# End of attention in a diffusion layer: casts of the layer input on ScalarE, and four output-gate weight tiles split ahead of the value products

## Chip, cores and metric

One core of a Trainium2 chip runs the whole kernel. The metric is the device time of one execution in microseconds (us); the runs of the kernel before have a median of 1772.09 us. The engines are called PE (TensorE), DVE (VectorE), ACT (ScalarE), POOL (GpSimd) and SP (SyncE). PE's weight loads are PEld.

## The reference, cut to what matters

One layer of a diffusion backbone: 512 latent tokens and 256 context tokens of 1024 channels go through a combined input projection into three mixers (pooling, mLSTM, SSD), a gated merge, and a mixture of 32 experts. The change lies at the end of the mLSTM, which the kernel computes as attention over all tokens, and at the start of its output gate:

```python
def mlstm_out(h, o, norm_g):
    hn = h * lax.rsqrt(jnp.mean(h * h, axis=-1, keepdims=True) + EPS)
    hn = hn.reshape(b, l, D_MLSTM) * norm_g.astype(F32)
    return (jax.nn.sigmoid(o.astype(F32)) * hn).astype(o.dtype)
```

Here `h` is, for 4 heads of 256 channels and for both directions, the sum over keys of (exponential weight x score) x value, divided by max(|denominator|, exp(-m)). `o` is the normed layer input times 1024 columns of `w_in`.

## The kernel before

**Split products.** Most projections run as three products of halves: an operand is cast to fp32r (the high half), and the low half is the operand less its high half. `tile_w3` (line 871) sums weight-high x input-high, weight-high x input-low and weight-low x input-high in one bank; a tile of 128 output channels takes 24 matmuls. The weight tiles come in chunks of 2 MB through a ring of two (`ring`, loaded by SP); DVE casts a tile into one of four slots of `w_high` (`high_weights`, line 1530), and POOL subtracts in place in the ring (`low_weights`, line 563, which waits on `w_hi`). `high_operand` (line 1534) and `low_operand` (line 570) do the same for the layer input `hT`: eight tiles of 128x512 into `h_high1` and `hT_low`. `h_high1` lies where the keys `kT` were, so it can be filled only when the last score matmul is done.

**Attention.** Scores come head by head: `score(h)` (line 934) makes six key tiles of 128x512 on PE, `copy_scores` on ACT (line 1346) takes them out of the banks, `exps(h, d)` on ACT (lines 1357, 1362, 1363) makes the exponential weights of one direction from a row `mrow` spread over the partitions and from masked diagonals, `weights(h, d)` on DVE (line 1709) multiplies them by the scores, `weigh(h, d)` on PE (line 947) multiplies by the values, and `outputs(h, d)` on DVE (lines 1718 to 1725) divides and adds into `hsum`. A value product of one head and direction has four query tiles, in three banks (4, 6, 7) by turns: the fourth query tile waits until DVE has taken the first one out (`av_read`).

**What sets the order.** Every engine runs its own program in order, and the engines meet by semaphores. On PE the order is score(0), then for each head weigh(h, 0), score(h + 1), weigh(h, 1), then the eight output-gate tiles "o", which wait for all eight low halves of the input (`op_lo`) and for the low half of each weight tile (`w_lo`). On DVE the order is line 1699 (which waits for three exponentials of ACT), then for each head weights(h, 0), outputs(h - 1, 1), weights(h, 1), outputs(h, 0). In the last head the eight casts of the input and the first four weight casts of "o" stand between weights(3, 1) and outputs(3, 0). On POOL the order is: the DMA that writes `m_scr`, a wait for the last matmul by v, then for each head a DMA that spreads a row of `m_scr` over the partitions (line 637) and two masks (line 644), then the eight subtracts of the input and the subtracts of the "o" weights. ACT's `exps(h, d)` waits for that DMA and that mask. After the last exponentials ACT waits for all 32 outputs, and then squares `hsum` (line 1377).

Of the kernel before, what the change touches and what calls it, by code (L numbers as in the profile page):

```python
# [8 lines left out]
KT = D // P  # L9
# [5 lines left out]
HEADS = 4  # L15
# [38 lines left out]
def build(nc, x, c, ctx_in, c_ctx, w_ada, b_ada, g_norm_mix, g_norm_ffn, w_in, pool_w, pool_scale,  # L54
# [6 lines left out]
    ACT = mybir.ActivationFunctionType  # L61
# [24 lines left out]
    for n, (name, _) in enumerate(chunks):  # L86
        first_chunk.setdefault(name, n)
# [32 lines left out]
    place = {(name, i): g for g, (name, i, e) in enumerate(items)}  # L120
# [23 lines left out]
    def unit_end(u):  # L144

        name, m = units[u]
        return place[(name, 2 * m + 1 if name in ("k", "B", "x") else m)] + 1
# [27 lines left out]
    with es:  # L175
# [3 lines left out]
        def sem(name):  # L179
            return es.enter_context(nc.semaphore(name))  # L180
# [42 lines left out]
        def halves(name, at, *dims):  # L223
            at_pad = nc.sbuf_tensor(f"before_{name}", [P, at], f32) if at else ExitStack()
            with at_pad, nc.sbuf_tensor(name, [P, *dims], mybir.dt.float32r) as t:
                return t[tuple([slice(None)] * (1 + len(dims)))]
# [11 lines left out]
        h_high1 = halves("h_high1", R0, KT, T)  # L238
# [17 lines left out]
        def area(at, *dims):  # L256
            n = 1
            for d in dims:
                n *= d
            ap = arena[:, at:at + n]  # L260
            if len(dims) == 2:
                ap = ap.rearrange("p (a b) -> p a b", a=dims[0])
            if len(dims) == 3:
                ap = ap.rearrange("p (a b c) -> p a b c", a=dims[0], b=dims[1])
            return ap

        ring = [area(CH * s, KT, 512) for s in range(NW)]
        hT = area(12288, KT, T)
# [157 lines left out]
        gemm_done = sem("gemm_done")  # L426
# [29 lines left out]
        w_hi, w_lo, op_hi, op_lo, h_back = sem("w_hi"), sem("w_lo"), sem("op_hi"), sem("op_lo"), sem("h_back")  # L456
# [13 lines left out]
        def arrived(eng, n):  # L470

            eng.wait_ge(chunk_in[n % NW], 16 * (n // NW + 1))
# [26 lines left out]
        def raw_tile(u, of=ring):  # L499

            name, m = units[u]
            return of[(first_chunk[name] + m // 4) % NW][:, :, P * (m % 4):P * (m % 4) + P]
# [3 lines left out]
                    [(mlstm_conv_w[0].rearrange("j n -> (j n)"), 64), (mlstm_conv_b[0], 16)],  # L506
                    [(ssd_conv_w[0].rearrange("j n -> (j n)"), 64), (ssd_conv_b[0], 16)]]
        n_rows = [sum(n for _, n in part) for part in VEC_ROWS]
        n_vec = sum(len(part) for part in VEC_ROWS)
        V_BADA, V_C, V_GMIX, V_GFFN, V_PS, V_MG, V_SG, V_GF = 0, 48, 64, 72, 80, 88, 96, 104  # L510
# [43 lines left out]
        def _(pool):  # L554
# [3 lines left out]
            def low_weights(name, lo, hi):  # L558

                for m in range(lo, hi):  # L560
                    u = unit_no[(name, m)]
                    pool.wait_ge(w_hi, u + 1)
                    g.tensor_tensor(raw_tile(u, ring_low), raw_tile(u), w_high[u % NHI].bitcast(f32), ALU.subtract).then_inc(w_lo, 1)  # L563

            def low_operand(n, whole, low, high, lo=0, hi=KT):

                for m in range(lo, hi):
                    pool.wait_ge(op_hi, 8 * n + m + 1)
                    whole_m, low_m, high_m = (ap[m] if isinstance(ap, list) else ap[:, m, :] for ap in (whole, low, high))
                    g.tensor_tensor(low_m, whole_m, high_m.bitcast(f32), ALU.subtract).then_inc(op_lo, 1)  # L570
# [58 lines left out]
            pool.wait_ge(mx_ok, 1)  # L629
            pool.dma_start(m_scr, mx[0:HEADS, :, TC:]).then_inc(m_out, 16)  # L630
            pool.wait_ge(m_out, 16)
            pool.wait_ge(gemm_done, place[("v", 11)] + 1)
            for h in range(HEADS):
                if h >= 2:
# [9 lines left out]
                    g.tensor_tensor(diag[d], mrow[h % 2][:, d, :].rearrange("p (i t) -> p i t", i=NC_LAT),  # L644
                                    mask[:, None, :].to_broadcast([P, NC_LAT, P]), ALU.add).then_inc(diag_ok, 1)
            low_operand(0, hT, hT_low, h_high1)
            low_weights("o", 0, 8)
            low_weights("mg1", 0, 4)
            low_operand(1, br1, br1_low, br1_high)
            low_weights("mg1", 4, 8)  # L650
# [566 lines left out]
        def _(act):  # L1217
            link = linker(act, alink)
            A = nc.scalar.activation
# [128 lines left out]
            def exps(h, d):  # L1348
                u = 2 * h + d
                act.wait_ge(m_bc[h % 2], 16 * (h // 2 + 1))  # L1350
                act.wait_ge(diag_ok, u + 1)
                if u >= 2:
                    act.wait_ge(av_done, NC_LAT * (u - 1))
                for cc in range(NC_ALL):
                    bias = bkey[:, cc, 4 * d + h:4 * d + h + 1]
                    if cc < NC_CTX:
                        A(attn[u % 2][:, cc, :], mrow[h % 2][:, d, :], ACT.Exp, scale=-1.0, bias=bias).then_inc(wexp, 1)
                        continue
                    j = cc - NC_CTX
                    lo, hi = ((j + 1) * P, T) if d == 0 else (0, j * P)  # L1360
                    if hi > lo:
                        A(attn[u % 2][:, cc, lo:hi], mrow[h % 2][:, d, lo:hi], ACT.Exp, scale=-1.0, bias=bias)
                    A(attn[u % 2][:, cc, P * j:P * j + P], diag[d][:, j, :], ACT.Exp, scale=-1.0, bias=bias
                      ).then_inc(wexp, 1)
# [4 lines left out]
            for h in range(1, HEADS):  # L1369
                copy_scores(h)  # L1370
                exps(h, 0)
                exps(h, 1)

            act.wait_ge(av_read, 32)
            for h in range(HEADS):
                for i in range(NC_LAT):
# [138 lines left out]
        def _(dve):  # L1515
# [8 lines left out]
            def high_weights(name, m):  # L1524

                u = unit_no[(name, m)]
                arrived(dve, first_chunk[name] + m // 4)
                if u >= NHI:
                    dve.wait_ge(gemm_done, unit_end(u - NHI))
                v.tensor_copy(w_high[u % NHI], raw_tile(u)).then_inc(w_hi, 1)  # L1530

            def high_operand(high, whole, m):
                whole_m, high_m = (ap[m] if isinstance(ap, list) else ap[:, m, :] for ap in (whole, high))
                v.tensor_copy(high_m, whole_m).then_inc(op_hi, 1)
# [167 lines left out]
            def weights(h, d):  # L1702
                u = 2 * h + d
                for cc in range(NC_ALL):
                    j = cc - NC_CTX
                    dve.wait_ge(wexp, 6 * u + cc + 1)
                    dve.wait_ge(act_read, read_no[place[("S", NC_ALL * h + cc)]][1])
                    lo, hi = (0, T) if cc < NC_CTX else ((j * P, T) if d == 0 else (0, (j + 1) * P))
                    v.tensor_tensor(attn[u % 2][:, cc, lo:hi], attn[u % 2][:, cc, lo:hi], scores[:, cc, lo:hi],
                                    ALU.mult).then_inc(wmul, 1)  # L1710

            def outputs(h, d):
                u = 2 * h + d
                for i in range(NC_LAT):
                    n = NC_LAT * u + i
                    b = bank[(4, 6, 7)[n % 3]]
                    dve.wait_ge(av_done, n + 1)
                    link(v.tensor_scalar(den[:, 0:1], b[:, HD:HD + 1], -1.0, em[:, i, 4 * d + h:4 * d + h + 1],
                                         ALU.mult, ALU.max))
                    link(v.tensor_tensor(den[:, 0:1], den[:, 0:1], b[:, HD:HD + 1], ALU.max))  # L1720
                    link(v.reciprocal(den[:, 1:2], den[:, 0:1]))
                    if d == 0:
                        v.tensor_scalar(hsum[:, h, i, :], b[:, 0:HD], den[:, 1:2], None, ALU.mult).then_inc(av_read, 1)  # L1723
                    else:
                        v.scalar_tensor_tensor(hsum[:, h, i, :], b[:, 0:HD], den[:, 1:2], hsum[:, h, i, :],
                                               ALU.mult, ALU.add).then_inc(av_read, 1)

            dve.wait_ge(em_ok, 1)
            for h in range(HEADS):
                weights(h, 0)  # L1730
                if h >= 1:
                    outputs(h - 1, 1)
                weights(h, 1)
                if h == HEADS - 1:
                    dve.wait_ge(gemm_done, place[("S", 6 * HEADS - 1)] + 1)
                    for m in range(KT):
                        high_operand(h_high1, hT, m)
                    for m in range(4):
                        high_weights("o", m)
                outputs(h, 0)  # L1740
            outputs(HEADS - 1, 1)

# [162 lines left out]
            for m in range(KT):  # L1905
# [20 lines left out]
                o = rows(pooled[:, m, :])  # L1926
# [201 lines left out]
```

## Time and profile before

| what | us |
|---|---|
| median of three runs (lowest, highest) | 1772.09 (1771.64, 1774.39) |
| profiled execution, its own time | 1770.64 |
| its span | 1768.9 |
| PE busy, share of the span | 1563.8, 88% |
| DVE, ACT, POOL busy | 860.5, 412.9, 471.3 |
| mean granted clock of PE | 0.94 |

Times within the trace count from the start of the span; the profiled execution takes 1.7 us more than its span. Busy time of an engine that others don't wait for costs nothing, so the rows below are read for who waits for whom. The stretch that the change touches goes from about 266 us (the last matmul by v) to about 401 us (the first matmul of the output gate). The granted clock is a share of 2.4 GHz: 1.00 is 2.4 GHz, 0.50 is 1.2 GHz.

### The profile page before, as it was taken

The numbers are of one execution on the slowest core, as the hardware profiler recorded it, in microseconds if no ns is written. First come the engines' busy times: TensorE is split into PE (matmuls) and PEld (weight loads), VectorE is DVE, ScalarE is ACT, GpSimd is POOL, SyncE is SP. The second block draws the span as 40 slices with busy tenths as digits, with TensorE's granted clock in tenths as the row PEclk, the third lists the DMA queues.
The fourth block names the chain that finished last, engine by engine and source line by source line (L and its number), as shares of the span: only waits on it lengthen the run. The fifth ranks groups of instructions, "written<-read, shape, count | busy, mean of one in ns | idle before, by whom it ended". The sixth has DMA issues, their size and how long they took to land.

```text
span 1768.9 us, 25056 instructions
## 1 busy us (share of the span) xinstructions
PE 1563.8 (88%) x9881; PEld 1047.6 (59%) x9882; DVE 860.5 (49%) x1270; ACT 412.9 (23%) x815; POOL 471.3 (27%) x314
## 2 busy tenths in 40 slices
PE   4999998959999998879699999864999999999990
PEld 2688445648788785555578778743444444444440
DVE  2898303573446675437736945335333333323335
ACT  2422104313002124631200110024222222222221
POOL 2332201143643314334545555503000000000002
PEclk9999999979999998889889999986999999999995
DMA  9212512001221213338023412550899999999964
GB/s 324 89 48 95 143 48 84 12 1 48 95 96 56 89 48 143 143 118 310 1 95 119 143 48 96 194 143 1 343 430 429 428 430 428 428 431 428 428 256 172
DMA packets 66941, 329.95 MB, mean 187 GB/s; under 512 B 3868, under 2 KB 4236, under 8 KB 53824
## 3 DMA queue, kind: packets, MB, share of 16 engines
q1 hardware_dynamic: 58320, 292.56, 41.9%
q0 software_dynamic: 5504, 27.76, 4.5%
q10 hardware_dynamic: 3056, 8.79, 1.3%
q8 instruction: 41, 0.67, 0.2%
q14 instruction: 20, 0.16, 0.0%
HBM read 311.98 MB, written 17.13 MB: 186 GB/s over the span
## 4 chain that ended last, share of the span: by engine, by line
PE 70%; DVE 12%; DMA 9%; ACT 4%; issue 2%; SPq 1%; ACTq 1%; POOL 0%; DVEq 0%; POOLq 0%
PE bank L871 33%; PE bank L1194 9%; DMA arena<-in_w_exp_up_dram 6%; PE bank L1211 5%; PE bank L915 5%; PE bank L1172 4%; PE bank L947 3%; PE bank L1019 3%; PE bank L934 2%; DMA arena<-in_w_ada_dram 2%; PE bank L1201 1%; DVE arena L1924 1%; ACT arena L1408 1%; DVE w_high L1530 1%; DMA arena<-in_w_in_dram 1%
## 5 line engine op out<-in xcount | busy, mean ns | idle before, releaser
L563 POOL TENSOR_TENSOR ring_low<-arena,w_high 128x1024 fp32r<-128x1024 f32 x104 | 263.1, 2534 | 329.5 <-DVE w_high L1530 329.5
L1194 PE MATMUL bank<-arena 128*64 128x512 f32 x1056 | 233.9, 593 | 6.4 <-DMA arena<-in_w_exp_up_dram 5.4
L871 PE MATMUL bank<-hT_low,w_high 128*128 128x512 f32 x576 | 227.2, 394 | 0.0
L1530 DVE CAST w_high<-arena 128x1024 fp32r<-128x1024 f32 x104 | 98.5, 953 | 189.4 <-PE bank L871 133.4
L1194 PEld LDWEIGHTS bank<-arena 128*64 128x64 f32 x1056 | 75.1, 137 | 159.0 <-issue 145.5
L871 PE MATMUL bank<-h_high,w_high 128*128 128x512 f32 x384 | 151.9, 396 | 0.6 <-DVE arena L1755 0.6
L871 PE MATMUL bank<-h_high,ring_low 128*128 128x512 f32 x384 | 150.3, 391 | 0.0
L1643 DVE SCALAR_TENSOR_TENSOR arena<-arena,vec 128x512 f32<-128x512 f32 (+1 forms) x156 | 133.5, 856 | 5.5
L748 POOL DMA_DIRECT2D arena<-mod_scr x1 | 0.6, 563 | 499.1 <-ACT ms L1507 499.1
L1172 PEld LDWEIGHTS bank<-arena 128*128 128x128 bf16 x3264 | 104.3, 99 | 40.3 <-issue 40.3
L871 PEld LDWEIGHTS bank<-hT_low,w_high 128*128 128x128 f32 x576 | 110.2, 191 | 22.6 <-issue 0.2
L1211 PE MATMUL bank<-arena 128*64 128x512 f32 x528 | 120.6, 598 | 0.0
L1172 PE MATMUL bank<-arena 128*128 128x64 bf16 x3264 | 108.8, 194 | 13.2 <-DVE arena L2046 13.2
L2077 DVE TENSOR_TENSOR arena<-bank,arena 64x512 f32<-64x512 f32 x66 | 42.3, 678 | 121.5 <-ACT arena L1502 121.5
L947 PE MATMUL bank<-arena 128*128 128x257 f32 x288 | 69.3, 403 | 23.8 <-DVE arena L1723 19.2
L1287 ACT ACTIVATE arena<-bank 128x512 f32<-128x512 f32 (+1 forms) x52 | 35.7, 691 | 212.7 <-PE bank L871 212.7
L915 PE MATMUL bank<-arena 128*128 128x512 f32 x192 | 82.8, 593 | 0.0
L871 PEld LDWEIGHTS bank<-h_high,w_high 128*128 128x128 f32 x384 | 72.7, 189 | 15.4 <-issue 0.8
L871 PEld LDWEIGHTS bank<-h_high,ring_low 128*128 128x128 f32 x384 | 72.6, 189 | 15.4
L947 PEld LDWEIGHTS bank<-arena 128*128 128x128 f32 x288 | 58.1, 203 | 36.2 <-DVE arena L1723 20.4
L871 PE MATMUL bank<-br_high,w_high 128*128 128x512 f32 x192 | 74.7, 389 | 0.0
L871 PE MATMUL bank<-br_high,ring_low 128*128 128x512 f32 x192 | 74.7, 389 | 0.0
(397 smaller groups left out, 2597.9 us busy)
## 6 DMA issues: line engine op xcount, KB each, us to landing
arena<-in_w_exp_gate_dram SPq DMA_DIRECT2D x32, 2048.0 KB, 16.6
arena<-in_w_exp_up_dram SPq DMA_DIRECT2D x32, 2048.0 KB, 19.6
arena<-in_w_exp_down_dram SPq DMA_DIRECT2D x32, 2048.0 KB, 17.9
arena<-in_w_in_dram SPq DMA_DIRECT2D x22, 2048.0 KB, 7.7
arena<-in_w_ada_dram SPq DMA_DIRECT2D x12, 2048.0 KB, 8.6
arena<-in_w_branch_dram SPq DMA_DIRECT2D x6, 2048.0 KB, 7.9
y_scr<-arena ACTq DMA_DIRECT2D x33, 256.0 KB, 7.7
arena<-a_scr POOLq DMA_DIRECT2D x4, 2048.0 KB, 9.0
```

What stands on the lines that cost most here:

```text
L563: g.tensor_tensor(raw_tile(u, ring_low), raw_tile(u), w_high[u % NHI].bitcast(f32), ALU.subtract).then_inc(w_lo, 1)
L871: ins = mm(bk(gi)[:, 0:n_tok], a[:, k, :], b, start=k + j == 0, stop=(k, j) == (KT - 1, 2))
L915: ins = mm(bk(gi)[:, :], tok, ring[n % NW][:, k, :], start=k == 0, stop=k == KT - 1)
L947: ins = mm(bank[(4, 6, 7)[n % 3]][:, 0:HD + 1], attn[u % 2][:, cc, P * i:P * i + P], vone[:, cc, (HD + 1) * h:(HD + 1) * (h + 1)], start=j ...
L1019: ins = mm(bk(gi)[:, :], hT[:, k, P * i:P * i + P], ring[n % NW][:, k, :], start=k == 0, stop=k == KT - 1)
L1172: ins = mm(bank[(0, 5)[half]][:, BS * (m % 4):BS * (m % 4) + BS], part[:, i, P * m:P * m + P], onehot[:, i, :], start=i + j == 0, stop=(i, ...
L1194: ins = mm(bank[1 + j][at:at + BS, :], xg[:, k, :], w[:, k, :], start=k < 2, stop=k >= KT - 2)
L1211: ins = mm(bank[3 + half][BS * odd:BS * odd + BS, :], aT[:, f + odd, :], w[:, f + odd, 512 * half:512 * half + 512], start=f == 0, stop=f ...
L1287: A(o, i_, ACT.Copy).then_inc(act_read, 1)
L1530: v.tensor_copy(w_high[u % NHI], raw_tile(u)).then_inc(w_hi, 1)
L1643: ins = v.scalar_tensor_tensor(a, src[:, j:j + w], tap(j), a, ALU.mult, ALU.add)
L2077: v.tensor_tensor(y_sb[0:BS, 512 * half:512 * half + 512], bank[3 + half][0:BS, :], y_low[0:BS, 512 * half:512 * half + 512], ALU.add).the ...
```

## The change

Three things are moved. The eight casts of the layer input into `h_high1` go from DVE to ACT, as copies behind the last exponentials. The first four weight casts of "o" on DVE go from the last head to the front of attention, behind line 1699 and ahead of weights(0, 0). POOL's four subtracts of these weight tiles go ahead of the first DMA that spreads a row of `m_scr`. DVE then goes from weights(3, 1) straight to outputs(3, 0).

```diff
             pool.wait_ge(m_out, 16)
+            low_weights("o", 0, 4)
             pool.wait_ge(gemm_done, place[("v", 11)] + 1)
...
             low_operand(0, hT, hT_low, h_high1)
-            low_weights("o", 0, 8)
+            low_weights("o", 4, 8)
...
                 exps(h, 1)
 
+            act.wait_ge(gemm_done, place[("S", 6 * HEADS - 1)] + 1)
+            for m in range(KT):
+                A(h_high1[:, m, :], hT[:, m, :], ACT.Copy).then_inc(op_hi, 1)
+
             act.wait_ge(av_read, 32)
...
+            for m in range(4):
+                high_weights("o", m)
             dve.wait_ge(em_ok, 1)
             for h in range(HEADS):
                 weights(h, 0)
                 if h >= 1:
                     outputs(h - 1, 1)
                 weights(h, 1)
-                if h == HEADS - 1:
-                    dve.wait_ge(gemm_done, place[("S", 6 * HEADS - 1)] + 1)
-                    for m in range(KT):
-                        high_operand(h_high1, hT, m)
-                    for m in range(4):
-                        high_weights("o", m)
                 outputs(h, 0)
             outputs(HEADS - 1, 1)
```

POOL from the DMA that writes `m_scr` to the first spread row, before and with the change (L563 is a weight subtract, L637 or L638 the spread of a row, L644 or L645 a mask of the diagonals; behind the change lines of the program count one to five more):

```order
L627 MEMSET arena 128x24
L630 DMA m_scr<-arena 8x1x512
L637 DMA arena<-m_scr 128x1024
L644 TENSOR_TENSOR arena<-arena,hide_past 128x512
L644 TENSOR_TENSOR arena<-arena,hide_next 128x512
```

```order
L627 MEMSET arena 128x24
L630 DMA m_scr<-arena 8x1x512
L563 TENSOR_TENSOR ring_low<-arena,w_high 128x8x128 x4
L638 DMA arena<-m_scr 128x1024
L645 TENSOR_TENSOR arena<-arena,hide_past 128x512
L645 TENSOR_TENSOR arena<-arena,hide_next 128x512
```

Four subtracts now stand between the write of `m_scr` and the first spread row.

DVE in the last head, from the last two attention products to the first output, before and with the change (L1709 or L1714 is the product, L1534 the cast of the input, L1530 the cast of a weight tile, the four rows from L1718 or L1723 on are one output):

```order
L1709 TENSOR_TENSOR arena<-arena 128x384
L1709 TENSOR_TENSOR arena<-arena 128x512
L1534 CAST h_high<-arena 128x512 x8
L1530 CAST w_high<-arena 128x1024 x4
L1718 TENSOR_SCALAR den<-bank,em 128x1
L1720 TENSOR_TENSOR den<-den,bank 128x1
L1721 RECIPROCAL den<-den 128x1
L1723 TENSOR_SCALAR arena<-bank,den 128x256
```

```order
L1714 TENSOR_TENSOR arena<-arena 128x384
L1714 TENSOR_TENSOR arena<-arena 128x512
L1723 TENSOR_SCALAR den<-bank,em 128x1
L1725 TENSOR_TENSOR den<-den,bank 128x1
L1726 RECIPROCAL den<-den 128x1
L1728 TENSOR_SCALAR arena<-bank,den 128x256
```

The twelve casts are gone from between the last product and the first output.

## Rows read from the trace of the kernel before

**Rows 1.** The page: the chain that ended last, by engine.

```profile
PE 70%; DVE 12%; DMA 9%; ACT 4%; issue 2%; SPq 1%; ACTq 1%; POOL 0%; DVEq 0%; POOLq 0%
```

**Rows 2.** The chain that ended last, end of attention: start, us, what.

```profile
355.93 7.82 PE bank L947 x36
...
368.19 9.16 DVE h_high L1534 x8
377.34 8.82 DVE w_high L1530 x4
```

**Rows 3.** PE's timeline: start, us, engine, line, instruction, count, [idle before, releaser].

```profile
281.77 10.66 PE L947 MATMUL bank<-arena 128*128 128x257 f32 x36 [4.64 <-DVE arena L1709]
...
342.76 2.87 PE L947 MATMUL bank<-arena 128*128 128x257 f32 x12 [0.43 <-DVE arena L1723]
...
355.76 13.16 PE L947 MATMUL bank<-arena 128*128 128x257 f32 x60
387.25 13.42 PE L947 MATMUL bank<-arena 128*128 128x257 f32 x48 [18.32 <-DVE arena L1723]
```

**Rows 4.** DVE's timeline: line 1699, the first product, the first output of the last head.

```profile
268.84 0.36 DVE L1699 TENSOR_TENSOR coef<-coef,dt 128x192 f32<-128x192 f32 x1 [44.13 <-ACT tot L1338]
278.46 2.04 DVE L1709 TENSOR_TENSOR arena<-arena 128x512 f32<-128x512 f32 x3 [9.26 <-ACT arena L1357]
...
386.71 0.48 DVE L1723 TENSOR_SCALAR arena<-bank,den 128x256 f32<-128x256 f32 x1
```

**Rows 5.** Stretches: PE, PEld, DVE, ACT, POOL busy, PE's granted clock, DMA share, GB/s.

```profile
372.00:376.00 4.00, 0.00 (x0) 0.00 (x0) 4.00 (x4) 0.00 (x0) 4.00 (x4) 0.55 0.00 0
...
391.00:392.00 1.00, 1.00 (x4) 0.82 (x3) 0.00 (x0) 0.00 (x0) 0.00 (x0) 0.50 0.00 0
...
393.00:394.00 1.00, 1.00 (x6) 0.88 (x5) 0.82 (x4) 0.00 (x0) 0.00 (x0) 1.00 0.00 0
```

**Rows 6.** POOL's timeline in attention: spread row, masks, subtracts.

```profile
266.44 0.57 POOL L637 DMA_DIRECT2D arena<-m_scr  x1 [53.85 <-PE bank L915]
273.44 1.25 POOL L644 TENSOR_TENSOR arena<-arena,hide_past 128x512 f32<-128x512 f32 x1 [6.43 <-DMA arena<-m_scr]
...
341.02 1.77 POOL L644 TENSOR_TENSOR arena<-arena,hide_next 128x512 f32<-128x512 f32 x1 [5.98 <-ACT arena L1363]
368.69 11.44 POOL L570 TENSOR_TENSOR hT_low<-arena,h_high 128x512 fp32r<-128x512 f32 x8 [25.90 <-DVE h_high L1534]
380.09 10.59 POOL L563 TENSOR_TENSOR ring_low<-arena,w_high 128x1024 fp32r<-128x1024 f32 x4
```

**Rows 7.** ACT: timeline of attention; then two groups by line: busy, mean ns | idle.

```profile
277.66 1.32 ACT L1357 ACTIVATE arena<-arena,bkey 128x512 f32<-128x512 f32 x2
...
401.87 0.42 ACT L1377 ACTIVATE arena<-arena 128x256 f32<-128x256 f32 x1 [34.32 <-DVE arena L1725]
...
L1248 ACT ACTIVATE arena<-arena 128x512 f32<-128x512 f32 x4 | 4.0, 1156 | 0.0
L1471 ACT ACTIVATE arena<-arena 128x512 bf16<-128x512 f32 x8 | 5.0, 630 | 0.3
```

**Rows 8.** Casts and subtracts by line: duration ns min/median/max, first and last start.

```profile
L1530 DVE CAST w_high<-arena x104: 679/694/2914, 49.5 to 1143.6; 128x1024 fp32r<-128x1024 f32 x104
...
L563 POOL TENSOR_TENSOR ring_low<-arena,w_high x104: 2348/2400/4373, 53.4 to 1144.3; 128x1024 fp32r<-128x1024 f32 x104
...
L570 POOL TENSOR_TENSOR hT_low<-arena,h_high x8: 1371/1437/1703, 368.7 to 378.4; 128x512 fp32r<-128x512 f32 x8
...
L570 POOL TENSOR_TENSOR br_low_b<-arena,br_high x4: 1284/1293/1735, 462.5 to 466.7; 128x512 fp32r<-128x512 f32 x4
```

**Rows 9.** DMA: SP's loads from 224 us on, one of them in 264:276, m_scr's landing.

```profile
223.92 220.72 SPq L526 DMA_DIRECT2D arena<-in_w_in_dram  x4
...
arena<-in_w_in_dram SPq DMA_DIRECT2D x1, 2048.0 KB, 9.3
...
DMA to landing us min/median/max: 2.2/3.9/6.9
```

## Prediction

> **What bounds the kernel now.** I first read the page: 70% of the chain of waits that ended last lies on TensorE (PE) [rows 1]. So what counts is where PE stands still, or where its clock falls. Next I followed that chain through the end of attention [rows 2]. It leaves PE for long at two rows only: the eight casts into h_high (9.16 us) and the four casts into w_high (8.82 us), both on VectorE (DVE). PE's own timeline says what stops [rows 3]: PE ends at 368.92, stands still 18.32 us, until 387.25, for a DVE output (line 1723), and then runs 48 matmuls of the value product before the output gate starts at 400.67. The reason lies in DVE's order: behind its last attention product come the casts, from 368.19 to 386.16 [rows 2], and only then the first output, which frees the bank that PE waits for and ends at 387.19 [rows 4]. The output itself takes 1 us, so nearly the whole stall is casts.
>
> The clock is the second loss [rows 5]. With PE still, the granted clock falls within 372 to 376 (0.55 on the mean). It is 0.50 (1.2 GHz) yet in 391 to 392, nearly 5 us after PE has started again, and 1.00 (2.4 GHz) from 393. The smaller standstill of 4.64 us at the start of attention costs as much: its 36 matmuls take 10.66 us, where 36 behind no standstill take 7.82 [rows 2, 3], so 2.84 us more.
>
> GpSimd (POOL) uses the stall [rows 6]: the eight subtracts of the layer input (11.44 us from 368.69) and the first four of the gate weights (10.59 us from 380.09) lie inside it, beside the casts. So the casts cannot simply be taken out: POOL's subtracts must still be done when PE reaches the output gate.
>
> **The change, part by part.**
>
> *The eight casts to ACT.* ACT's last exponential ends at 367.55, and then ACT is idle for 34.32 us until the squares [rows 7], so the casts start at about 367.55. The wait put before them, for the last score matmul, was met long before, as ACT itself has copied that score out; the squares behind them wait for the last output anyway. No ACT cast to this type is in the trace. Its price lies between 0.61 us (two exponentials of this size in 1.32, each overlapping the next) and 1.16 us (the slowest copy of this size from SBUF); I take the 0.63 us of the cast of 128x512 to bf16 [rows 7], the nearest in shape and place. Even at 1.16 the casts come faster than POOL subtracts (1.29 to 1.44 us [rows 8]), so only the first one counts: POOL starts at about 368.3, and its eight subtracts take between 10.3 and 11.5 us. In the row they took 1.44 beside DVE's casts; with those gone I take 1.35, which ends at 379.1.
>
> *DVE straight to the outputs.* This is the pattern of the earlier heads. There PE waits 0.43 us for the output, then takes 2.87 us for the last 12 matmuls [rows 3] and 7.82 us for the next 36 [rows 2]. From 368.92 that makes 380.04, where the gate would start, against 400.67: **20.6 us earlier**, of which 17.9 are the stall (18.32 less 0.43) and 2.7 the slow clock (13.42 less 10.69 us for the same 48 matmuls). POOL's 379.1 is just ahead of 380.04, so this term stands with some 0.9 us of room.
>
> *Four weight casts and subtracts at the front.* The weight casts now stand on DVE before the first product, behind line 1699, which waits for ACT until 268.84 [rows 4]. Their chunk is the first of the loads issued from 223.92 on; even the slowest row, 9.3 us, has it there by 234 [rows 9], and the slots of w_high are free since q, which PE finished before it began on v. So the first cast runs from 269.2 to 269.9 (0.69 us [rows 8]). DVE has 9.26 us idle there [rows 4]; three more casts, stretched beside POOL to the 2.2 us of the row (8.82 for four), end at about 276.6. On DVE they cost nothing. Were that cover gone, they would cost up to 7.4 us.
>
> On POOL they are not free. The subtracts now stand ahead of the first DMA that spreads a row of m_scr, and POOL works in order. Before, that DMA is issued at 266.44, and its mask (line 644) ends at 274.69 [rows 6], 3 us before ACT's exponentials start at 277.66 [rows 7], behind the last score copy. Now POOL waits for the first cast, starts at 270.0, and needs 10.59 us as in the row: 280.6. Then the DMA is issued and lands after 3.9 us (the first one took 6.9, beside the 2 MB load of the next chunk, which took 9.3 from about 266 and is over by then [rows 9]): 284.5. With 0.1 us and the mask (1.25 us) ACT starts at 285.9 instead of 277.66: **8.2 us later**. PE has nothing else in its order before this value product, so its standstill there grows from 4.64 to 12.8 us. The slow clock behind it is paid already today, and the tail shows that a standstill of 18.32 us makes it no dearer: 2.7 us there, 2.84 after 4.64.
>
> For the bounds: with the shortest subtract (2.35 us [rows 8]) the delay is 7.0; with one subtract at the longest of 104 (4.37), a landing of 6.9 and a mask of 1.77 [rows 6] it is 13.4.
>
> The later spread rows keep their cover: the second moves by the same way and more, but its mask waits for an exponential, and its own exponentials come behind a whole head of scores (some 10 us of PE).
>
> *Weighing a rule.* The four casts take 8.82 us instead of some 2.8 at 0.69, while the four subtracts beside them take 2.65 instead of 2.40 each [rows 2, 6, 8]: the casts wait, POOL hardly does. The Trainium skill (SBUF — State Buffer, section "SBUF: two separate sides") calls the port pair that VectorE and GpSimd share an exclusive lock, held for the whole instruction. By that rule cast and subtract would take turns, and the sum would be 11.4 instead of 12.4 (first rival); the row has the subtracts back to back, and I take the row.
>
> **The sum.** 20.6 less 8.2 is 12.4 us. Everything behind starts from the last output or the gate's matmuls and moves along: ACT's squares, the other gate weights, the chunk loads. The profiled execution took 1770.64 us, which makes 1758.2; the median of the three runs is 1.45 above it, and from 1772.09 it makes **1759.7 us**.
>
> **The rivals.**
>
> *Taking turns at the front (0.08).* Four casts and four subtracts one by one take 4 x (0.69 + 2.40) = 12.4 us, so from 269.2 POOL ends at 281.6, 1.0 later than in the forecast: 11.4 gained, 1760.7. Against it: the 10.59 us for four in a row.
>
> *The front costs nothing (0.05).* If the weights were split while PE still multiplies by v, the DMA would go at 266.44 as before and the whole 20.6 would stay: 1751.5. Against it: DVE's wait for ACT until 268.84 stands ahead of the casts.
>
> *The wait moves to POOL's subtracts (0.07).* PE needs all eight before the gate. Were each at the longest of another such group, 1.74 [rows 8], they would end at 368.3 + 13.9 = 382.2; 2.2 us are lost, 10.2 gained: 1761.9. For it: only 0.9 us of room.
>
> *Slower (0.04).* POOL's order blocks the first exponentials for longer than the tail gives back. It decides when the delay passes 20.6, thus, with 3.9, 0.1 and 1.25 behind them, when the four subtracts end after 293.0. That would take casts and subtracts in turns, each as long as the longest beside the other: 4 x (2.2 + 4.37) = 26.3, to 295.5; with 6.9, 0.1 and 1.77 ACT starts at 304.3, 26.6 late. The kernel is 6.0 slower: 1778.1. Half of this chance I give to a milder form that ends near no change. Against it: 4.37 is the longest subtract of 104.
>
> **How the numbers follow.** A difference of 0.2%, about 3.5 us, is what a measurement here can tell from none. The forecast has 0.76. It and the rivals at 1751.5, 1760.7 and 1761.9 are all faster: 0.96 in all; 0.02 for no change, 0.02 for slower. The range: 13.6 gained (delay 7.0) from the profiled 1770.64 is 1757.0; 7.2 gained (delay 13.4) from 1772.09 is 1764.9, and the highest of three runs lies 2.3 above its median, of which I allow half: 1757 to 1766. It leaves out the free front and the slower case, 0.09, and the far ends of the rest.
>
> **What would show it.** In the new profile: PE's standstill before the last query tile of the last head's first direction is about 0.4 us, and the clock stays at 1.00 through to the gate; ACT's eight casts take about 0.6 us each; POOL runs four subtracts from about 270 to 280.6, then the DMA; ACT's first exponential is near 286, and PE idles some 13 us before its first value product. Wrong would be: a DMA that still goes at 266, POOL ending after PE at the gate (PE idle before line 871), or much more than 2.8 us lost to a slow clock behind the longer standstill.

## The result and the profile after

The changed kernel has a median of 1757.1 us in four runs (1756.06 to 1758.83), against 1771.87 for the kernel before beside it: a ratio of 0.9915, 95% interval 0.9898 to 0.9932, so 12 to 18 us faster. The forecast was 12.4 us and 1759.7 us. The profiled execution took 1757.3 us, with a span of 1755.5 against 1768.9.

Line numbers grow by up to five: PE's value product is line 948, the gate 872, DVE's weight cast 1535, the product 1714, the output 1728, ACT's new cast 1377. First PE's timeline of the changed kernel, columns as in [rows 3]; the first row is the first head's scores, which in the kernel before start at 266.56.

```profile
267.52 10.57 PE L935 MATMUL bank<-arena 128*128 128x512 f32 x24 [0.69 <-ACT arena L1331]
290.74 10.04 PE L948 MATMUL bank<-arena 128*128 128x257 f32 x36 [12.65 <-DVE arena L1714]
...
364.12 13.16 PE L948 MATMUL bank<-arena 128*128 128x257 f32 x60
377.73 10.67 PE L948 MATMUL bank<-arena 128*128 128x257 f32 x48 [0.44 <-DVE arena L1728]
```

The standstill of 18.32 us in the last head [rows 3] is 0.44 us now, and the 48 matmuls behind it take 10.67 instead of 13.42. At the start of attention the standstill has grown from 4.64 to 12.65. From the first scores to the gate (388.39 here, where the last value product ends) it is 120.9 us; before it was 400.67 less 266.56, 134.1. That is 13.2 us less.

POOL's timeline shows where the 12.65 come from (as [rows 6]).

```profile
270.91 10.46 POOL L563 TENSOR_TENSOR ring_low<-arena,w_high 128x1024 fp32r<-128x1024 f32 x4 [56.94 <-DVE w_high L1535]
281.32 0.58 POOL L638 DMA_DIRECT2D arena<-m_scr  x1
285.28 1.25 POOL L645 TENSOR_TENSOR arena<-arena,hide_past 128x512 f32<-128x512 f32 x1 [3.38 <-DMA arena<-m_scr]
...
376.50 9.87 POOL L570 TENSOR_TENSOR hT_low<-arena,h_high 128x512 fp32r<-128x512 f32 x8 [25.36 <-ACT h_high L1377]
```

It waits 56.94 us for DVE's first cast, then subtracts for 10.46, and only then sends the first spread row, which went at 266.44 before. The next rows are of DVE and of ACT (as [rows 4, 7]).

```profile
269.80 0.36 DVE L1704 TENSOR_TENSOR coef<-coef,dt 128x192 f32<-128x192 f32 x1 [44.13 <-ACT tot L1339]
270.08 6.80 DVE L1535 CAST w_high<-arena 128x1024 fp32r<-128x1024 f32 x4
```

```profile
286.62 1.33 ACT L1358 ACTIVATE arena<-arena,bkey 128x512 f32<-128x512 f32 x2 [7.90 <-POOL arena L645]
...
375.81 4.25 ACT L1377 ACTIVATE h_high<-arena 128x512 fp32r<-128x512 f32 x8
```

ACT now waits 7.90 us for POOL's mask before its first exponential; before, it went on without a wait. Its eight casts take 4.25 us. The last views are of the stretches (as [rows 5]), one row of the kernel before and then the changed kernel.

```profile
287.00:288.00 1.00, 1.00 (x6) 0.83 (x5) 0.27 (x2) 0.00 (x0) 0.28 (x1) 0.98 0.03 4
```

```profile
291.00:292.00 1.00, 1.00 (x3) 0.81 (x4) 1.00 (x2) 1.00 (x3) 0.19 (x1) 0.50 0.03 12
294.00:295.00 1.00, 1.00 (x5) 0.79 (x4) 1.00 (x2) 0.00 (x0) 1.00 (x1) 0.61 0.03 8
...
376.00:380.00 4.00, 3.56 (x17) 2.79 (x17) 3.42 (x13) 4.00 (x8) 3.50 (x3) 1.00 0.00 0
384.00:388.00 4.00, 4.00 (x20) 3.51 (x19) 2.14 (x9) 0.00 (x0) 2.37 (x2) 1.00 0.00 0
```

The clock stays at 1.00 in the last head. At the start it is 0.50 when PE begins again, and back within 294 to 295, about 4 us after the restart; before it came back at 287, some 5 us after 281.77. The 36 matmuls behind the restart take 10.04 us, where those of the kernel before take 10.66 [rows 3].

### The profile page after: what moved, and what is told of

Same layout as the page of the kernel before. It is cut to its first block, busy times and chain, and to the rows that moved or that the text cites. A ratio compares the mean times of both kernels' runs of the same rounds, so it can differ in the third digit from the quotient of the medians.

```text
span 1755.5 us, 25056 instructions
## 1 busy us (share of the span) xinstructions
PE 1562.1 (89%) x9881; PEld 1044.4 (59%) x9882; DVE 847.4 (48%) x1262; ACT 417.6 (24%) x823; POOL 472.0 (27%) x314
## 4 chain that ended last, share of the span: by engine, by line
PE 70%; DVE 10%; DMA 9%; ACT 5%; issue 3%; ACTq 1%; POOL 1%; SPq 0%; DVEq 0%; POOLq 0%
PE bank L872 36%; DMA arena<-in_w_exp_up_dram 6%; PE bank L1195 6%; PE bank L1212 5%; PE bank L916 5%; PE bank L1173 3%; PE bank L948 3%; PE bank L1020 3%; DMA arena<-in_w_ada_dram 2%; PE bank L935 2%; PE bank L1202 1%; ACT arena L1413 1%; DVE arena L2078 1%; PE bank L782 1%; PE bank L1042 1%
## 5 line engine op out<-in xcount | busy, mean ns | idle before, releaser
L563 POOL TENSOR_TENSOR ring_low<-arena,w_high 128x1024 fp32r<-128x1024 f32 x104 | 263.4, 2537 | 374.6 <-DVE w_high L1535 374.5
L1535 DVE CAST w_high<-arena 128x1024 fp32r<-128x1024 f32 x104 | 92.1, 892 | 190.9 <-PE bank L872 135.2
L1173 PE MATMUL bank<-arena 128*128 128x64 bf16 x3264 | 107.6, 194 | 13.2 <-DVE arena L2047 13.2
```

The costliest lines, as they stand in the source:

```text
L1173: ins = mm(bank[(0, 5)[half]][:, BS * (m % 4):BS * (m % 4) + BS], part[:, i, P * m:P * m + P], onehot[:, i, :], start=i + j == 0, stop=(i, ...
```

## Experiments

Every time below from the first scores to the first gate matmul is of one profiled execution; before it is 134.1. A ratio is that of whole runs to runs of the kernel before on the same chip. An edit is shown against the changed kernel where nothing else is said.

### The changed kernel again

The edit: none, only more runs.

> The changed kernel once more, with more runs. By the steps of the prediction the gain is 20.6 us at the end of attention less 8.2 at its start, 12.4 in all; the trace of the changed kernel shows 13.2 up to the first gate matmul. If that is all, the gain comes out between 12.4 and 13.5 us. The rival, that something behind the gate also became faster, wants about 14.8 us, as the first four runs have it, and a stretch behind the gate that is shorter by 1 us or more here too.

Measured: 1759.82 us median of six runs (1756.7 to 1762.81), ratio 0.9928, interval 0.9913 to 0.9943. The profiled execution needs 120.9 us from scores to gate, as the first one (389.97 less 269.06), though its span is 1761.0 and not 1755.5. So the 5.5 us between the two spans lie elsewhere. The gain by the medians is 12.2 us here (1772.06 less 1759.82) and 12.8 by the ratio, beside 14.8 in the first four runs. The chain of waits says where the part ahead lies. First the changed kernel, then this run of it:

```profile
70.39 66.80 PE bank L872 x384
```

```profile
71.94 66.78 PE bank L872 x384
```

In the kernel before, the first split product starts at 69.43, and from there to the first scores it is 197.1 us in all three. The first 70 us thus differ by up to 2.5 us from execution to execution. Behind the gate it is 1368.2 us before, 1367.1 and 1371.0 in the two executions of the changed kernel: the same code, 3.9 us apart. In the nine profiled executions of this document, that stretch takes 1367.1 to 1371.0 us, with the kernel before inside that span. So what a run gains above or below 13.2 us cannot be told from this scatter, and nothing speaks for the rival, a stretch behind the gate that became faster. What makes the scatter is not shown.

### The weight casts ahead of the wait

```diff
+            for m in range(4):
+                high_weights("o", m)
             dve.wait_ge(ssd_exp, 3)
...
-            for m in range(4):
-                high_weights("o", m)
             dve.wait_ge(em_ok, 1)
```

> Only the place of the four weight casts on VectorE differs from the changed kernel: they stand ahead of the wait for ACT's three exponentials instead of behind it. My theory, that POOL's queue is blocked because the first cast waits until 269, has POOL subtract from about 232 on, the first spread row issued at 266 to 267, ACT's first exponential at 277.7, PE's standstill there back at 4.6 us, and 20.6 us gained against the kernel before (8 more than the changed kernel). The rival, that the late first exponential comes from something else in POOL's or the DMA's work at the front, has it at 285 to 287 still, and 12 to 13 us gained.

Measured: 1749.33 us, ratio 0.9871 (0.9854 to 0.9888). POOL's, ACT's and PE's timelines:

```profile
234.18 10.46 POOL L563 TENSOR_TENSOR ring_low<-arena,w_high 128x1024 fp32r<-128x1024 f32 x4 [21.16 <-DVE w_high L1535]
266.55 0.58 POOL L638 DMA_DIRECT2D arena<-m_scr  x1 [21.91 <-PE bank L916]
```

```profile
278.04 1.32 ACT L1358 ACTIVATE arena<-arena,bkey 128x512 f32<-128x512 f32 x2
```

```profile
282.14 10.52 PE L948 MATMUL bank<-arena 128*128 128x257 f32 x36 [4.64 <-DVE arena L1716]
```

The subtracts are done while PE still multiplies by v, the spread row goes at 266.55, the standstill is 4.64 us again, and scores to gate take 113.3 us: 20.8 less than before. The whole cost of the change at the front is the place of four casts behind a wait that they do not need.

### POOL's subtracts between the DMA and its masks

```diff
-            low_weights("o", 0, 4)
             pool.wait_ge(gemm_done, place[("v", 11)] + 1)
...
                 pool.dma_start(mrow[h % 2], m_scr[h].partition_broadcast(P)).then_inc(m_bc[h % 2], 16)
+                if h == 0:
+                    low_weights("o", 0, 4)
                 pool.wait_ge(m_bc[h % 2], 16 * (h // 2 + 1))
```

> POOL's four subtracts stand behind the first spread row's DMA and ahead of its masks, the rest is the changed kernel. If the 8.2 us of delay are a sum of subtracts in POOL's queue and of the landing behind them (theory), the DMA goes at 266.4, the subtracts end at 280.6, the mask at 281.9, ACT's first exponential is 4.2 us late instead of 8.2, and the gain is 16.4 us. If the spread row waits for something else, or the subtracts are slower beside its DMA, it stays near 12.4.

Measured: 1753.74 us, ratio 0.9891 (0.9873 to 0.9908). POOL's timeline and PE's:

```profile
267.23 0.57 POOL L637 DMA_DIRECT2D arena<-m_scr  x1 [53.67 <-PE bank L917]
270.69 10.52 POOL L563 TENSOR_TENSOR ring_low<-arena,w_high 128x1024 fp32r<-128x1024 f32 x4 [2.89 <-DVE w_high L1536]
281.17 1.25 POOL L646 TENSOR_TENSOR arena<-arena,hide_past 128x512 f32<-128x512 f32 x1
```

```profile
286.64 10.23 PE L949 MATMUL bank<-arena 128*128 128x257 f32 x36 [8.72 <-DVE arena L1715]
```

The DMA lands beside the subtracts, the mask follows them at once, and PE's standstill is 8.72 us, 4.1 more than 4.64, where the changed kernel has 8.0 more. Scores to gate take 117.1 us, 17.0 less than before, against 16.4 expected. So of the 8.0 us of delay about half (4.1) is that the subtracts outlast the landing, and the other half that the landing came behind them. The 0.6 us above the expected gain are mostly a cheaper slow clock (10.23 for 10.66).

### The casts on ACT alone

```diff
                 weights(h, 1)
+                if h == HEADS - 1:
+                    for m in range(4):
+                        high_weights("o", m)
                 outputs(h, 0)
```

The casts of the input stay on ACT; the weight casts and POOL's subtracts are where they were before the change.

> Only the casts of the layer input go to ACT; the four weight casts stay on VectorE in the last head ahead of the outputs, and POOL's subtracts stay at the end. Theory: the casts run from 368.3 beside POOL's input subtracts, stretched to 8.8 us, the first output ends at 378.1, PE stands still some 9.3 us instead of 18.3, the slow clock behind it stays (13.4 us for the last 48 matmuls), and 9.1 us are gained. The rival, that the stretch of the casts came from the casts of the input and not from POOL, has the four in 2.8 us, the standstill near 3.3 us without a slow clock, and POOL's weight subtracts as the last wait before the gate.

Measured: 1758.59 us, ratio 0.992 (0.9903 to 0.9937). PE's timeline and DVE's:

```profile
378.55 12.19 PE L947 MATMUL bank<-arena 128*128 128x257 f32 x48 [7.13 <-DVE arena L1727]
```

```profile
370.68 6.79 DVE L1534 CAST w_high<-arena 128x1024 fp32r<-128x1024 f32 x4
```

Scores to gate take 121.7 us, 12.4 less than before; I expected 9.1. The casts are stretched, which the rival denied, but to 6.79 us for four and not to 8.8, and the slow clock behind the standstill cost 1.5 us and not 2.7 (12.19 less 10.69). So this half alone does almost as much as the whole change.

The durations of the four casts say what stretches them: the kernel before, this one, and the changed kernel (columns as in [rows 8]).

```profile
L1530 DVE CAST w_high<-arena x4: 1745/2284/2823, 377.3 to 383.3; 128x1024 fp32r<-128x1024 f32 x4
```

```profile
L1534 DVE CAST w_high<-arena x4: 1745/1753/1772, 370.7 to 375.7; 128x1024 fp32r<-128x1024 f32 x4
```

```profile
L1535 DVE CAST w_high<-arena x4: 684/1759/2841, 270.1 to 274.0; 128x1024 fp32r<-128x1024 f32 x4
```

A cast takes 0.69 us when it starts ahead of POOL's first subtract, 1.75 while POOL subtracts the input, and 2.83 while it subtracts weights. Here all four meet subtracts of the input. In the kernel before two meet those and two the subtracts of weights, which makes 8.8; in the changed kernel two start ahead of POOL and two meet subtracts of weights, which makes 6.8 again.

### The front part alone

```diff
                     for m in range(KT):
                         high_operand(h_high1, hT, m)
-                    for m in range(4):
-                        high_weights("o", m)
```

This edit is against the kernel before, and shows what leaves the last head. The weight casts and subtracts stand at the front as in the change; the casts of the input are on DVE as before.

> Only the front part of the change: the four weight casts and subtracts move to the start of attention, the eight casts of the input stay on VectorE ahead of the outputs. Theory: ACT's first exponential is 8 us late, as in the changed kernel; in the last head eight casts (some 9 us beside POOL's subtracts) still stand before the first output, so PE stands still some 9.5 us instead of 18.3, and the slow clock behind it costs 1.5 to 2.8 us. 8.8 us given back, 8 paid, up to 1.5 from a cheaper slow clock: 0.5 to 3 us faster up to the first gate matmul, which a whole run can hardly tell from no change. The rival, that ACT's part and the front part each bring about half of the changed kernel's gain, has 6 us.

Measured: 1772.2 us, ratio 0.998 (0.9966 to 0.9995), and 131.5 us from scores to gate, 2.6 less than before. PE's timeline:

```profile
289.10 9.79 PE L948 MATMUL bank<-arena 128*128 128x257 f32 x36 [12.86 <-DVE arena L1710]
...
384.90 12.28 PE L948 MATMUL bank<-arena 128*128 128x257 f32 x48 [9.50 <-DVE arena L1724]
```

The standstill at the front is paid in full (12.86), the other is halved (9.50): the two nearly cancel, and the rival with 6 us is out. The halves do not add up to the change: 12.4 and 2.6 us alone, 13.2 together. ACT's part leaves 7.13 us of standstill, of which the front part removes 6.7, and it pays 8.0 for that; what it gains is the slow clock, 1.5 us in the last head and 0.6 at the front.

### PE kept busy at the front

The edit, on the kernel with the early casts:

```diff
             score(0)
+            pe.wait_ge(em_sum, 1)
+            for n in range(5):
+                mm(bank[5][:, :], kT[:, n % 2, 0:P], qT[:, n % 2, :], start=True, stop=True)
             for h in range(HEADS):
```

The kernel with the early casts ran beside it:

> The kernel with the four weight casts ahead of the wait for ACT, once more beside the next one, on the same chip: 20.8 us less than the kernel before up to the first gate matmul, 18 to 23 us in the whole, the scatter of the rest included.

> The same, with five more matmuls of keys and queries into a bank that nobody reads, put between the first head's scores and its first value product, where PE stands still for 4.6 us. They add work that the output does not use. Theory: PE is busy through nearly all of that time, the granted clock stays at 1.00, and the 36 matmuls behind it take 7.8 us instead of 10.5, so the first gate matmul comes 2.3 to 2.7 us earlier than without them. The rival, that the clock falls at the start of attention whatever PE does, has them at 10.5 still, and nothing gained or 0.5 us lost.

Measured: 1751.06 us without the added matmuls, ratio 0.987 (0.9856 to 0.9885), and 1747.23 with them, ratio 0.9847 (0.9835 to 0.986). PE's timelines at the first value product, without and with them (each matmul of this type has two rows in the trace, so five count as 10):

```profile
282.35 9.49 PE L948 MATMUL bank<-arena 128*128 128x257 f32 x36 [4.64 <-DVE arena L1716]
```

```profile
277.45 4.45 PE L957 MATMUL bank<-arena 128*128 128x512 f32 x10
282.26 8.07 PE L948 MATMUL bank<-arena 128*128 128x257 f32 x36 [0.35 <-DVE arena L1719]
```

With work in the gap the clock stays up. The stretch that follows, without and with it:

```profile
282.00:284.00 2.00, 1.65 (x4) 1.38 (x5) 1.72 (x4) 2.00 (x6) 1.34 (x1) 0.50 0.00 0
```

```profile
282.00:284.00 2.00, 1.74 (x8) 1.55 (x9) 1.72 (x4) 2.00 (x6) 1.33 (x1) 1.00 0.04 8
```

The granted clock is 1.00 instead of 0.50, and the 36 matmuls take 8.07 us. That is 1.4 us less than in the run beside it and 2.45 less than in the earlier run of the same kernel (10.52): the slow stretch itself varied by 1 us between the two, as the clock was back 2.9 us after the restart in one and 5.0 in the other. Scores to gate take 110.9 us with the added matmuls, 112.3 and 113.3 without. So the rival, a clock that falls whatever PE does, is out, and the size was as expected only against the earlier run. This version is faster than the kernel before and the changed one, and so is the one with early casts alone.

## Why the prediction came out as it did

**What bounds the kernel** held: with the casts gone from between DVE's last product and its first output, PE waits 0.44 us, and the clock does not fall.

**The tail** came out to a tenth: 377.28 to 388.39 is 11.1 us, where the kernel before needs 31.75 from the same point: 20.6 earlier. The room for POOL was larger than thought. Its eight subtracts took 9.87 us, not 10.8, and ended at 386.37, 2.0 us before the gate; a single one took 1.27 us with DVE's casts gone, where 1.35 was taken. So the rival in which the wait moves to POOL's subtracts is out. ACT's cast took 0.616 us against 0.63 taken, beside POOL's subtracts. The Trainium skill (SBUF — State Buffer, section "Who interferes with whom") says that ACT has ports of its own and waits for no other engine; the row agrees, with 0.615 to 0.617 us for all eight.

**The front** cost 8.0 us of standstill where 8.2 were worked out: 10.46 us of subtracts for 10.59, and the mask 0.3 us ahead of the time given, counted from the first scores. The mechanism, POOL's queue behind a cast that waits for ACT, is shown by the kernel that moves the casts only. The rival with a free front is that kernel, not the change. *Taking turns* did not come at its price: from the first cast's start to the last subtract's end it is 11.3 us (270.08 to 281.37), where the forecast had 11.4 and the rival 12.4. But the 2.2 us per cast that I took was a mean of two kinds, as the durations above show: a cast beside a subtract of weights takes 2.83 us instead of 0.69. The Trainium skill's rule of an exclusive lock (SBUF — State Buffer, section "SBUF: two separate sides") fits what such a cast pays, about one subtract; the subtract beside it took at most 2.79 us against 2.34 for the one without a cast, so it lost 0.45 at most, less than a whole cast.

**The slow clock behind the longer standstill** was mis-sized. I took the same 2.84 us for 12.8 as for 4.64 us of standstill. It was 2.23 (10.04 less 7.81) and in the second execution of the changed kernel 2.36. The runs show why no single row gives this term: behind a standstill of the same 4.64 us the 36 matmuls took 10.66 us in the kernel before, and 10.52 and 9.49 in two executions of the kernel with early casts. The price follows the time until the clock is back, some 5 us after the restart in the kernel before and 4 in the changed one. So the attention gained 13.2 us instead of 12.4: 0.6 by this term and 0.2 by the shorter standstill.

**The range** is the step that failed. Its low end was the largest gain of the bounds (13.6) from the profiled execution, 1757.0; upward I allowed 1.1 us for the scatter of a median, downward nothing. The median came out at 1757.1, on that edge, and by the ratio just beyond it (0.9915 x 1771.87 is 1756.8). Two things took it there. The term of the slow clock at the front, put at no change, measured 0.6 us in favour. And of the 14.8 us between the medians some 1.5 lie outside the attention, while the two profiled executions, 1770.64 and 1757.3, are 13.3 apart: that is scatter, which the range left at nothing on this side. It lies in the first 70 us and behind the gate, and the three runs of before, 2.75 us apart, had shown its size already. Of ten runs of the changed kernel three lie under 1757 and three over 1759.7. That the second series has a median of 1759.82, next to the 1759.7 of the forecast, is luck as much as the 1757.1 is: the sum was 0.8 us short in its own stretch, and the range around it too narrow downward.

The slower rival needed a subtract of 4.37 us each; the longest here was far from it, 2.79.

## What to carry to other kernels

When work is pulled forward to empty a critical place, look at the queue that it lands in: here four subtracts of 10.5 us moved ahead of a 4 us DMA, and gave back 8 of 20.6 us. Put the producer ahead of waits that it does not need; the same four casts some 36 us earlier, in a stretch where DVE and POOL wait anyway, cost nothing. For a change of under 1%, take the scatter of whole runs from both sides into the range, and judge the mechanism by the one stretch that it touches, which came out alike to 0.1 us in two executions of the changed kernel and 1.0 apart in two of the kernel with early casts, all of that the slow clock.

## What the runs showed of the hardware

The price of a slow clock behind a standstill did not grow with the standstill: 1.7 to 2.8 us after 4.64 us, 1.5 after 7.13, 2.4 after 8.72, 1.6 after 9.50, 2.0 to 2.4 after 12.6 to 12.9, and 2.7 after 18.32. It grew with the time until the granted clock was back at 1.00: 1.5 to 2.0 us where that was 2.9 to 3.5 us after the restart, 2.2 to 2.4 at 4.0 to 4.4, and 2.7 to 2.8 at 5.0 to 5.6. At 4.64 us it differed by 1 us between two executions of the same kernel with the same standstill; what decides when the clock comes back is not shown. Five matmuls whose result nobody reads, in a gap of 4.6 us, kept the granted clock at 1.00 and paid for themselves.

A weight cast of DVE (0.69 us) took 1.75 us beside POOL's subtracts of the input (1.26 us without a cast beside them, 1.70 with one) and 2.83 us beside its subtracts of weights (2.34 without, 2.79 with). So the cast pays 1.1 and 2.1 us, a little less than the POOL instruction that it meets takes alone, and a mean over a group of casts tells little where the group meets two kinds.
